# Modulation products with the conditioning vectors stationary, four tiles at once in column groups, and the gate part of layer one computed inside the GLA heads

## The diff under test

It does four things.

1. In the heads, the ten tiles of 128 output channels become three rounds of four tiles: 4 of keys-and-values, 4 of layer two, then 2 of layer two and 2 of layer one's gate. `cT`, padded with zeros from 9 to 32 columns, is stationary, the weights move in pieces of 128 columns, and the four tiles of a round go to partitions 0, 32, 64, 96 of one bank. ACT copies the 128 by 128 result to `mrow`, TensorE turns it (`turn_modulation`), and ACT writes four slices of 9 columns to `mod`. Round 0 stands between z4 and z5, its turn after z5; round 1 stands at `t = 1`, turned at `t = 2`; round 2 at `t = 3`, turned at `t = 4`. Nothing of it is left at `t` of 5 and later.
2. The third group (gate) leaves the setup; its 8 tiles are the 2 per head above.
3. POOL loads each round as two halves of 1 MB (round 2 as four DMAs of 512 KB), in a buffer with room for one round: a round's load is issued when the round before has been summed. Round 1's load stands in POOL's stream before the next head's query and key weights, round 2's and the next head's round 0 behind them.
4. To make room in SBUF, `restart` moves into a part of `B2` that is overwritten in each head, so SP loads it again per head, behind the last chunk's scores; and the split of the 16 low-rank columns moves into the slot of the key weights, so ACT splits the key weights only after the low-rank product.

```diff
...
-        GROUPS = 3
+        GROUPS = 2
...
-                            mm = nc.tensor.matmul(psM[0:NC, j // 2, (j % 2) * 256:(j % 2 + 1) * 256], cT[:, k, :], w[:, j, k, :],
+                            mm = nc.tensor.matmul(psM[0:NC, j // 2, (j % 2) * 256:(j % 2 + 1) * 256], cT[:, k, 0:NC], w[:, j, k, :],
...
+                nc.vector.memset(cT[:], 0.0).then_inc(s_cT, 1)
...
-                for k in range(KC - 2):
+                for k in range(KC):
                     low(k)
-                modulations(2)
-                for k in range(KC - 2, KC):
-                    low(k)
...
-        wlow, lowh, lowl = K["wlow"], part("wlow_high", [P, KC, RANK]), part("wlow_low", [P, KC, RANK])
+        wlow, lowh, lowl = K["wlow"], wh[:, 1, :, 0:RANK], wl[:, 1, :, 0:RANK]
...
+        cum, restart = K["B2"][:, NL, :], K["B2"][:, NL - 1, :]
...
-        wm = tile("wm", [P, MS, KC, P])
+        wm = tile("wm", [P, 2, KC // 2, GROUP * P])
+        mrow = tile("mrow", [P, P])
...
+        def mod_tile(i, r, j):
+            if r == 0:
+                return i * 4 + (M_KV + j)
+            return i * 6 + (M_B + 4 * (r - 1) + j) if r == 1 or j < 2 else i * 2 + (M_A + 16 + j - 2)
...
-        M_UNITS = [15, 16, 21, 23, 25, 27, 28, 29, 30, 31]
-        M_CHUNK = [[], [2], [3], [4], [5], [6], [7], [], [8, 9]]
-        UNITS = 32
+        M_SUM, M_TURN = [14, 21, 25], [16, 23, 27]
+        Z_UNITS = [9, 10, 11, 12, 13, 15]
+        UNITS = 28
...
+                    if not last:
+                        sp.wait_ge(s_lv, CH * i + CH)
+                        apart(sp, passed["sp"])
+                        sp.dma_start(restart, A["restart"]).then_inc(s_restart, 16)
...
+                def load_mod(i, r):
+                    pool.wait_ge(s_proj, i * UNITS + (M_SUM[r - 1] + 1 + (UNITS if r else 0)))
+                    apart(pool, passed["pool"])
+                    for half in range(2):
+                        ks = slice(half * KC // 2, (half + 1) * KC // 2)
+                        if r == 0:
+                            pool.dma_start(wm[:, half], wkv[:, ks, bass.ds(i * 4 * P, 4 * P)]).then_inc(s_wm[half], 16)
+                        elif r == 1:
+                            pool.dma_start(wm[:, half], wb[:, ks, bass.ds(i * 6 * P, 4 * P)]).then_inc(s_wm[half], 16)
+                        else:
+                            pool.dma_start(wm[:, half, :, 0:2 * P], wb[:, ks, bass.ds(i * 6 * P + 4 * P, 2 * P)]).then_inc(s_wm[half], 16)
+                            pool.dma_start(wm[:, half, :, 2 * P:4 * P], wa[:, ks, bass.ds(i * 2 * P + 2 * D, 2 * P)]).then_inc(s_wm[half], 16)
                 def head(i, last):
                     for n in range(Z_TILE, TILES):
                         load(i, n)
-                    for n in range(MODS):
-                        pool.wait_ge(s_proj, i * UNITS + (UNITS + M_UNITS[n - MS] if n >= MS else M_UNITS[n - MS]) + 1)
-                        apart(pool, passed["pool"])
-                        src = wkv[:, :, bass.ds(i * 4 * P + n * P, P)] if n < 4 else wb[:, :, bass.ds(i * 6 * P + (n - 4) * P, P)]
-                        pool.dma_start(wm[:, n % MS], src).then_inc(s_wm[n % MS], 16)
-                        if n == 3 and not last:
-                            load(i + 1, Q_TILE)
-                            load(i + 1, K_TILE)
-                            load_g2(i + 1)
+                    load_mod(i, 1)
+                    if not last:
+                        load(i + 1, Q_TILE)
+                        load(i + 1, K_TILE)
+                        load_g2(i + 1)
+                    load_mod(i, 2)
+                    if not last:
+                        load_mod(i + 1, 0)
                 load_g2(0)
+                load_mod(0, 0)
...
-                    def modulate(n):
-                        pe.wait_ge(s_wm[n % MS], 16 * (MODS // MS * i + n // MS + 1))
-                        b = bank(i, M_UNITS[n])
-                        for k in range(KC):
-                            mm = nc.tensor.matmul(psP[:, b, 0:NC], wm[:, n % MS, k, :], K["cT"][:, k, :], start=(k == 0), stop=(k == KC - 1))
+                    def modulate(r):
+                        b = bank(i, M_SUM[r])
+                        for half in range(2):
+                            pe.wait_ge(s_wm[half], i * 64 + (16, 32, 64)[r])
+                            for k in range(half * KC // 2, (half + 1) * KC // 2):
+                                for j in range(GROUP):
+                                    mm = nc.tensor.matmul(psP[j * TS:(j + 1) * TS, b, 0:P], K["cT"][:, k, :], wm[:, half, k % (KC // 2), j * P:(j + 1) * P],
+                                                          start=(k == 0), stop=(k == KC - 1))
                         mm.then_inc(s_proj, 1)
+                    def turn_modulation(r):
+                        b = bank(i, M_TURN[r])
+                        pe.wait_ge(s_pfree, i * UNITS + 2 + M_SUM[r] + 1)
+                        nc.tensor.transpose(psP[:, b, 0:P], mrow[:], ident[:]).then_inc(s_proj, 1)
...
+                        if u == 5:
+                            modulate(0)
+                        project(i, Z_UNITS[u], Z_TILE + u // 3, u % 3)
+                    turn_modulation(0)
...
-                        for n in M_CHUNK[t]:
-                            modulate(n)
+                        if t in (1, 3):
+                            modulate(t // 2 + 1)
+                        if t in (2, 4):
+                            turn_modulation(t // 2)
...
-                    modulate(NT)
...
-                    modulate(NT + 1)
...
                 high(0, Q_TILE, None)
+                act.wait_ge(s_lowps, 1)
                 high(0, K_TILE, None)
-                act.wait_ge(s_lowps, 1)
...
-                    def modulation(n):
-                        b = done(i, M_UNITS[n])
+                    def copy_modulation(r):
+                        A_(mrow[:], psP[:, done(i, M_SUM[r]), 0:P], ACT.Copy).then_inc(s_pfree, 1)
+                    def modulation(r):
+                        b = done(i, M_TURN[r])
                         apart(act, passed["act"])
-                        A_(mod[:, bass.ds(mod_tile(i, n), 1), :].rearrange("p a c -> p (a c)"), psP[:, b, 0:NC], ACT.Identity,
-                           bias=vec[:, bass.ds(mod_tile(i, n), 1)]).then_inc(s_pfree, 1)
+                        for j in range(GROUP):
+                            last = A_(mod[:, bass.ds(mod_tile(i, r, j), 1), :].rearrange("p a c -> p (a c)"), psP[:, b, j * TS:j * TS + NC], ACT.Identity,
+                                      bias=vec[:, bass.ds(mod_tile(i, r, j), 1)])
+                        last.then_inc(s_pfree, 1)
...
```

More of the change, by code:

```diff
@@ L541, in gla @@
                                                    sem("o_normed"), sem("o_gated"))
[L542 removed]
+        s_restart = sem("restart_in")
+        s_wm = [sem(f"w_mod_in{b}") for b in range(2)]
         wkv, wb = A["ada_w_kv"].rearrange("(k p) n -> p k n", p=P), A["ada_w_b"].rearrange("(k p) n -> p k n", p=P)
[L545 to L547 removed]
+        wa = A["ada_w_a"].rearrange("(k p) n -> p k n", p=P)
+        def mod_tile(i, r, j):
+            if r == 0:
+                return i * 4 + (M_KV + j)
+            return i * 6 + (M_B + 4 * (r - 1) + j) if r == 1 or j < 2 else i * 2 + (M_A + 16 + j - 2)
         win = A["w_in_a"].rearrange("(k p) n -> p k n", p=P)
@@ L647, in weights, with project @@
                     pe.wait_ge(s_lo, TILES * i + (SPLITS + n + 1))
-                def project(i, unit, n):
-                    mm = products(psP[:, bank(i, unit), 0:THIRD], lambda a, k: W[a][:, n % 2, k, :], lambda b, k: thirds(H[b][:, k, :])[unit % 3])
+                def project(i, unit, n, third=None):
+                    part = unit % 3 if third is None else third
+                    mm = products(psP[:, bank(i, unit), 0:THIRD], lambda a, k: W[a][:, n % 2, k, :], lambda b, k: thirds(H[b][:, k, :])[part])
                     mm.then_inc(s_proj, 1)
@@ L882, in head @@
                         A_(Gs[:, :, t * P:t * P + n], psO[:, 0:2 * n].rearrange("p (a t) -> p a t", a=2), ACT.Copy).then_inc(s_oev, 1)
-                        for m in M_CHUNK[t]:
-                            modulation(m)
+                        if t in (1, 3):
+                            copy_modulation(t // 2 + 1)
+                        if t in (2, 4):
+                            modulation(t // 2)
                         if t == 5 and not last:
```

41 lines of the change are left out of this document (18 added, 23 removed).

## What the kernel has to compute

```
mod = silu(c) @ w_ada + b_ada      # c: 9 conditioning vectors (1 prompt, 8 samples) of 1024 channels
h   = rms_norm(x) * (1 + mod[scale]) + mod[shift]
x   = x + mod[gate] * out          # at the end of each layer
```

## Baseline

| | |
|---|---|
| three runs | 1906.65, 1907.25, 1913.28 us, median 1907.25 |
| profiled execution | 1917.24 us, of which the span in the trace is 1915.4 us |
| PE busy / PEld busy | 1634.3 / 1430.1 us |
| DVE / ACT busy | 807.5 / 703.7 us |
| granted TensorE clock, mean | 0.898 of 2.4 GHz |
| DMA | 179.21 MB, mean 94 GB/s |
| setup | 0 to 88 us of the span |
| GLA, four heads | 88 to 731 us |
| everything behind it | 731 to 1915 us |

### One profiled run, no edit

How to read it: one execution, slowest core, us unless ns; L and a number is a source line. 1 busy time by engine, 2 the same in 40 slices (tenths; PEclk the granted TensorE clock), 3 DMA queues, 4 the chain that set the end, 5 groups by cost and what they waited for, 6 DMA issues and landing times. The chain is left out here.

```text
span 1915.4 us, 31336 instructions
## 1 busy us (share of the span) xinstructions
PE 1634.3 (85%) x10531; PEld 1430.1 (75%) x10531; DVE 807.5 (42%) x1510; ACT 703.7 (37%) x1261; POOL 219.5 (11%) x359
## 2 busy tenths in 40 slices
PE   6899999999999996959999844788787887887798
PEld 3389889889989985958999743567566675765598
DVE  4527427525524634344211161534445354454521
ACT  2433134125114313124333241554544545555511
POOL 0011101101000000000000012031312312113000
PEclk8999889968969977979999976999898998998899
DMA  8621222123123124240332224132322332221443
GB/s 301 215 67 45 81 90 78 56 80 105 41 78 91 45 70 146 89 158 34 113 101 68 80 82 121 47 95 85 96 71 87 94 86 87 67 83 57 141 124 90
DMA packets 148140, 179.21 MB, mean 94 GB/s; under 512 B 14003, under 2 KB 121170, under 8 KB 148027
## 3 DMA queue, kind: packets, MB, share of 16 engines
q1 hardware_dynamic: 115610, 99.55, 16.4%
q0 software_dynamic: 21472, 65.07, 11.5%
q10 hardware_dynamic: 10944, 12.98, 2.0%
HBM read 139.84 MB, written 37.70 MB: 93 GB/s over the span
## 5 line engine op out<-in xcount | busy, mean ns | idle before, releaser
L1681 POOL DMA_DIRECT2D B<-in_cache_v x256 | 138.3, 540 | 461.9 <-issue 461.9
L1927 ACT ACTIVATE at_S<-at_S,at_nmx 128x256 f32<-128x256 f32 (+7 forms) x128 | 98.2, 768 | 180.7 <-DVE at_nmx L2059 180.7
L1120 PE MATMUL op_ps<-op_G_high,op_w_high 128*128 128x352 f32 x384 | 127.2, 331 | 28.8 <-DVE op_G_low L1192 24.1
L630 PE MATMUL gl_psP<-Hh,gl_w_high 128*128 128x352 f32 x384 | 131.0, 341 | 3.2 <-ACT gl_qT L813 1.6
L630 PE MATMUL gl_psP<-Hl,gl_w_high 128*128 128x352 f32 x384 | 128.1, 334 | 0.0
L630 PE MATMUL gl_psP<-Hh,gl_w_low 128*128 128x352 f32 x384 | 128.0, 333 | 0.0
L1120 PE MATMUL op_ps<-op_G_high,op_w_low 128*128 128x352 f32 x384 | 125.3, 326 | 0.0
L1120 PE MATMUL op_ps<-op_G_low,op_w_high 128*128 128x352 f32 x384 | 125.2, 326 | 0.0
L2059 DVE CUSTOM_DVE_ANT_0 at_S<-at_psS,at_bias 128x512 f32<-128x512 f32 (+3 forms) x128 | 70.2, 586 | 83.0 <-PE at_psS L1716 83.0
L1716 PE MATMUL at_psS<-at_kT,at_qT 64*128 64x512 f32 (+3 forms) x384 | 98.1, 625 | 3.3 <-DVE at_qT L2032 3.3
L1120 PEld LDWEIGHTS op_ps<-op_G_high,op_w_high 128*128 128x128 f32 x384 | 74.0, 193 | 31.3 <-DVE op_G_low L1192 25.7
(11 more groups left out here) (308 smaller groups left out, 4034.7 us busy)
## 6 DMA issues: line engine op xcount, KB each, us to landing
B<-in_cache_k SPq DMA_DIRECT2D x256, 64.0 KB, 1.9
B<-in_cache_v POOLq DMA_DIRECT2D x256, 64.0 KB, 2.2
w<-in_w_in_a POOLq DMA_DIRECT2D x24, 512.0 KB, 5.6
gl_wm<-in_ada_w_b POOLq DMA_DIRECT2D x24, 512.0 KB, 4.6
gl_wm<-in_ada_w_kv POOLq DMA_DIRECT2D x16, 512.0 KB, 6.0
w<-in_w_in_b POOLq DMA_DIRECT2D x16, 512.0 KB, 4.9
su_w<-in_ada_w_a POOLq DMA_DIRECT2D x6, 1024.0 KB, 8.2
su_w<-in_ada_w_a SPq DMA_DIRECT2D x6, 1024.0 KB, 8.8
```

What stands on the lines that cost most here:

```text
L630: mm = nc.tensor.matmul(out, stationary(a, k), moving(b, k), start=(k == 0 and n == 0), stop=(k == KC - 1 and n == 2))
L1120: mm = nc.tensor.matmul(ps[:, u % 2, 0:THIRD], ws[:, b, k, :], thirds(gs[:, k, :])[j], start=(k == 0 and n == 0), stop=(k == KC - 1 and n ...
L1681: pool.dma_start(vc[:, bass.ds(n, 1), :], A["cache_v"][bass.ds(page, 1), :, i:i + 1, :].rearrange("n p h d -> p (n h) d")).then_inc(s_vc, 16)
L1927: A_(s, s, ACT.Exp, scale=-1.0, bias=nmx[:, t % 2, comp, chunk:chunk + 1], accum_out=rsum[:, t % 2, comp:comp + 1]).then_inc(s_exp, 1)
```

## Forecast, written ahead of the run

TensorE's stream was taken to bound the four GLA heads. Gains of 70.7 us less rounds 22.6, turns 2.4 and split 1.05 gave 44.6, so the median goes from 1907.25 to 1863 us, range 1846 to 1883.

## Measured

The edit saved 2.3% of the run time.

Over four runs each, the kernel before has a median of 1910.15 us (1906.65 to 1913.28) and the changed one 1868.1 us (1865.39 to 1875.83): a ratio of 0.977, 95% interval 0.9745 to 0.9795, faster. The forecast was 1863 in a range of 1846 to 1883. The profiled execution of the changed kernel took 1869.95 us.

A forecast was written before the change was run, and what follows sets the result against it.

The forecast's parts named there:

- The sum: Whole kernel: gains of 70.7 us less 22.6 for rounds, 2.4 for turns and 1.05 for the split, 44.6 us.
- The rounds: In the heads: 64 passes cost 1.88 us a round, as at line 1784; 12 rounds cost 22.6 us.
- the rival that the groups don't overlap: In the rounds: 7.0 us each, sum 61 us worse, 1924 us, slower than before; chance 0.04.
- The drain between tiling modes: Around each round: a rival with at most 0.25 us twice per round, 6 us in all, 1869 us; chance 0.05.
- Behind z5: From z5's end to levels(0): TensorE idles 3.0 us, DVE bounds at 16.3; old mean 17.2 taken, no gain from two tiles.
- Steps of 1 to 5 and the tail: First three heads, t of 1 to 6 and samples: removed tiles give 8.5 + 3.3 + 7.0 = 18.8 us per head.
- the final sums: End of the last head: they wait for DVE's 3.22 us, some 3.4 after line 764, and 2.5 us come off.
- The rival of a clock that returns sooner in the tail: Outputs 6, 7 and samples: full clock returns sooner, 3 to 4 us per head come off, 1850 us; chance 0.12.
- The start: Setup and first head's beginning: dropping the gate group gains 0 to 1.3 us, taken as 0; setup ends at 87.6.
- The low-rank split: Before the copy of the low-rank result: ACT splits the key weights while TensorE waits, plus 1.05 us, once.
- Round 2's load: POOL, t = 1 to 3: 12.4 us available, landing at 8 to 12; late-load rival near 1892 us, chance 0.08.
- The last head: From t = 5 DVE's 3.9 us bounds the step; three steps give 1.5 us, tiles and final sums together 14.3.

The follow-up runs named there:

- e1: The changed kernel with each round as one product of 512 columns instead of four column groups; median 1932.1 us, ratio 1.0094 to the kernel before.
- e4: The changed kernel with the passes of every round issued twice; median 1894.9 us, ratio 0.9899 to the kernel before.
- e2: The kernel before with its tiles moved from t = 6 and the samples to t of 1 to 5; median 1933.3 us, ratio 1.0095.
- e9: e2 with each tile pass moving all 72 columns of cT instead of 9; median 1899.0 us, ratio 0.9916 to the kernel before.
- e3: The changed kernel with the gate group of modulations computed in the setup as well; median 1868.4 us, ratio 0.9748 to the kernel before.
- e7: The changed kernel with round 0 moved behind z5 and round 2 in front of output 6; median 1852.0 us, ratio 0.9673 to the kernel before.
- e6: The changed kernel with round 2 moved from t = 3 to the front of output 6; median 1858.2 us, ratio 0.9709 to the kernel before.
- e5: The changed kernel with round 0 issued behind z5 instead of between z4 and z5; median 1867.1 us, ratio 0.9756 to the kernel before.

## Looking back

### Why the prediction was right

**The sum.** 44.6 us were forecast for the profiled execution, and the span fell by 47.2, the GLA end by 45.6. The medians fell by 42.0: the profiled execution of before lies 7.1 us above the median of the four runs, that of after 1.9 above its own, and the 5.2 between them are no part of the gain. The forecast of 1863 counted from the lower median of three runs, 1907.25. Cut at levels(0) of heads 1 and 4, as the stretches show them (172.5 and 640.9 before, 175.9 and 603.8 after):

| stretch | forecast by its own terms | measured |
|---|---|---|
| start to levels(0) of head 1 | +2.1 (round 1.88, split 1.05, behind z5 -0.8) | +3.4 |
| three heads, levels(0) to levels(0) | -37.0 (3 x 12.56, behind z5 +0.7) | -40.5 |
| rest of the last head | -9.9 (14.3 less two rounds, two turns) | -8.5 |
| together | -44.8 (44.6 but for rounding) | -45.6 |

The second profile of the change gives +3.2, -38.1 and -8.2, together -43.1. So of the 3.5 us that the three heads gained beyond the forecast, 2.4 are no more than two profiles of one kernel differ by.

**The rounds** were right to the hundredth, 1.89 for 1.88: the row of line 1784, far off in the attention, was the same product. e1 shows that the overlap is real and would have decided the sign: the stage 60.1 us longer against the 61 of the rival that the groups don't overlap, and slower than before, as that rival had it. The drain between tiling modes that the Trainium skill ("TensorEngine Tiling (Array Packing)", Tiling Modes) names can't cost more than little here. The prediction took it that the 1.88 us of line 1784 hold both switches. They run from the round's start to the next one's, and so hold the switch behind the round and not the one in front. In front, the round at `t = 1` starts 0.31 us after the pair of products before it (191.04 to 191.35), where a tile of before started 0.22 us after the same pair (to 195.54 in the earlier trace rows):

```profile
195.32 0.39 PE L695 MATMUL gl_psO<-gl_ec,gl_state 128*128 128x128 f32 x2
```

That is 0.09 us a round, 1.1 us in all, which the sum left out; e4 leaves at most 0.2 us a round for the switch behind. The 0.25 us twice per round that the prediction gave a drain didn't come.

**Behind z5** a size was off, and it is the term of the sum that was mis-sized most clearly. DVE's bound of 16.3 us and the idle time (3.0 forecast, 3.16 measured) were right. But I took the old mean, 17.2, because I expected the idle time to bring the half clock, as at `t = 6`. In this profile it came in none of the first three heads. The fourth has 0.90, which DVE's bound covers, so all four stretches are 16.3. That is worth 0.9 us a head, 3.6 in all. The reason given ("the tiles themselves, with 9 columns moving, stood right before the fall") was named and then not followed. Behind the same pair the four heads have 0.81, 1.00, 0.90 and 0.81 in the kernel before, 0.81 and three times 0.90 in e2, and 1.00 four times in e9, where 72 columns move. In the change no such pair is left.

The idle time isn't free of the fall either. Over its two profiles the change has 1.00 in seven of eight stretches, but e3, whose stream in the heads is the same, has 0.90 in two of four. TensorE and the stretch in e3's second head:

```profile
306.83 0.38 PE L653 MATMUL gl_psP<-gl_w_high,Hh 128*128 128x256 f32 x1 [3.16 <-DVE gl_w_low L952]
...
308.14 0.41 PE L653 MATMUL gl_psP<-gl_w_low,Hh 128*128 128x256 f32 x1
308.36 0.42 PE L653 MATMUL gl_psP<-gl_w_high,Hl 128*128 128x256 f32 x1
```

```profile
303.40:319.86 16.46, 13.30 (x99) 13.03 (x97) 14.87 (x30) 11.51 (x17) 1.40 (x2) 0.90 0.47 171
```

From 1.3 us behind the wait on, the starts lie 0.22 us apart instead of 0.12. What decides whether the clock falls here stays open. But at 0.90 the stretch is still no longer than 16.5 us, in every kernel that shows it; only e4, with the doubled round, has once 0.80 and 17.5 us. So 16.3 to 16.5 was the right size, and 17.2 had in it the 0.81 of the pair.

**Steps of 1 to 5 and the tail.** The idle time at `t = 6` stayed 3.6 us, as forecast. The samples and the final sums came out as said, with the final sums 3.41 us behind the samples' state products (line 764 before), waiting for DVE, for a forecast of 3.4. The three heads gained 40.5. The tiles less rounds and turns give 37.7, and 16.3 us behind z5 in place of the old 16.3, 16.5 and 18.1 gives 2.0; 0.8 us is left over, less than two profiles differ by. The rival of a clock that returns sooner in the tail had 3 to 4 us a head; at most a small part of it came, and the runs don't separate it.

**The start** cost 1.3 us more than forecast, and 2.2 more if the 0.9 better behind z5 is set aside. The first GLA product is 0.76 late (88.55 to 89.31). The prediction gave the setup a gain of 0 to 1.3, and had it end at 87.6; it ends at 88.3, outside that and on the other side. But the setup scatters by more than this between kernels that share it (the GLA starts in the table). The low-rank split costs 0.94 for 1.05 (TensorE's wait for the copy, 1.38 to 2.32). The rest is the clock, 0.83 for 0.91 between 120 and 140 us, 1.6 us of those 20; what brought it down there was not tried and stays open. The setup's last row of DVE now has a wait of 1.0 us for ACT in front of it:

```profile
87.07 1.26 DVE L463 TENSOR_TENSOR Hl<-B,Hh 128x1056 fp32r<-128x1056 f32 x1 [1.00 <-ACT B L225]
```

It answers to the earlier trace rows, where the same row starts at 86.31 behind a wait of 0.16. The wait isn't new: the rows before that one had it as well (1.00 at 77.25, 79.52 and 81.78), and at the end DVE's work for the gate group filled it. ACT sets the pace in both. In e3, with the group back, the last row has its 0.16 again, GLA starts at 88.88, and the stage takes 601.7 us for 602.5 and 605.2. So 0.4 us of the start at most could hang on the group, and they lie within the scatter.

**Round 2's load**, the tight one, was not late. GpSimd's issues, and the sizes with the median from issue to landing, between 190 and 215 us:

```profile
194.07 0.79 POOL L624 DMA_DIRECT2D gl_wm<-in_ada_w_b  x1 [28.95 <-PE gl_psP L731]
...
196.34 0.76 POOL L625 DMA_DIRECT2D gl_wm<-in_ada_w_a  x1
```

```profile
gl_wm<-in_ada_w_b POOLq DMA_DIRECT2D x2, 512.0 KB, 5.5
gl_wm<-in_ada_w_a POOLq DMA_DIRECT2D x2, 512.0 KB, 6.1
```

The last is issued 2.3 us behind the first and has landed some 9 us after it, near 203; round 2 starts at 205.48. That is in the 8 to 12 of the forecast, with 2 us to spare.

**The last head** gained 8.5 for 9.9. The step is the one where DVE is the bound: three steps without tile were to give 1.5 together, and there a handover more or less may count. It wasn't tried by itself, and the cause stays open.

### What to carry to other kernels

Where a product has few vectors on one side, make them stationary only if several such products can run side by side in column groups: alone it gained nothing here (84.6 us on TensorE for 93.4, and the kernel was no faster than before), in four groups it took 23.5 us. Look elsewhere in the same trace for the instruction form before guessing its price. And when short products leave a stream, look where TensorE now idles: moving a round into each of two idle times, and a split out of DVE's way, gave some 25 us more than the change itself had. And read a stage from its own first instruction: in e1 5 us of the apparent loss, in e7 3 us of hidden gain, lay in a setup that the edit left alone.

### What the runs showed of the hardware that was not expected

- A pair of tiles with 9 columns moving (32 passes, 3.5 us, no idle time around them) was followed by the lower clock level, 0.81 over 36 us; with 72 columns and nearly the same spacing of the passes (110 ns for 109) the clock stayed at 1.00. So it is in the same steps of all four heads (0.76 in the other three, for 1.00). Between e2 and e9 lie 33.5 us at GLA's end.
- An idle time of TensorE of 3.16 us behind dense projections left the clock at 1.00 for the next 13 us in seven of eight stretches of the change, and was followed by a fall (0.90 over the stretch) in two of four of e3, which has the same stream there. One of 3.60 us at `t = 6`, behind the chunk steps, was followed by products at half speed in each of the first three heads (state update 1.06 us); with a round and 1.71 us of idle time in its place, as in e6, the same update took 0.60 in each.
- A round of 64 passes with 128 by 32 stationary, between products with 128 by 128, starts 0.09 us later behind the same pair of products than a 128 by 128 tile did, and costs 1.89 us from there to the next instruction; without the column groups, one product of 512 columns per pass, it is 7.05 us of busy time.
- The length of a stage that no edit touches went from 1171.6 to 1180.5 us between kernels, and the first GLA product stood at 89.15 to 94.38 us in kernels with one and the same setup. A gain of 7 us in one stage, as e5's, can vanish in the median of the whole for that reason, while the stage shows it.
